# Hybrid decoder trunk on 8 cores: layer 0's weights cast on chip, whole-chunk scores, paired LayerNorm sums, states' decays on GpSimd

## The chip, the cores and the metric

One Trainium2 chip, one program on its 8 cores, no communication between them. The time is the device time of the slowest core in microseconds (us). The engines in the text: PE (TensorE, matmuls), DVE (VectorE), ACT (ScalarE), POOL (GpSimd), SP (SyncE, which only issues transfers here), and the 16 DMA engines of a core. A difference of under 0.3% (about 8 us) can't be told from none.

## The reference, cut to what matters

Two layers. Layer 0 runs SSD heads (Mamba-2) and RG-LRU channels off one input projection, layer 1 runs GLA and HGRN2 heads the same way. Each layer is `h = LN(alpha*h + mixer(h))`, then `h = LN(alpha*h + sqrelu_mlp(h))`, with D = 1024 and D_FF = 4096. Eight prompts of 16 meta + 2048 tokens, and 128 decode samples of 8 tokens with states of their own, which come in and go out. The lines that the change touches:

```python
# LayerNorm
mu = jnp.mean(xf, -1); var = jnp.mean(jnp.square(xf - mu), -1)
# GLA / HGRN2, per chunk
scores = jnp.einsum('nbthk,nbshk->nbhts', qv * jnp.exp(b - b_ref), kv * jnp.exp(b_ref - b))
scores = jnp.where(causal, scores, 0.0)
o, s_next = q_c @ s, s * jnp.exp(bl_c)[..., None] + jnp.einsum('bshk,bshv->bhkv', k_c, v_c)
# SSD, per chunk
s = s * jnp.exp(bl_c)[..., None, None] + jnp.einsum('bsgN,bsghp->bghpN', b_c, xd_c * te_c[..., None])
```

All products run in bf16 on PE, with f32 sums, so the f32 weights have to be cast once.

## The kernel before, in words

**Tiling.** Each core takes one prompt and 16 samples. Channels lie on the 128 partitions, tokens along the free dimension. `WIDTH` (L22) gives the passes: four of 512 tokens and one of 144 (the last 16 prompt tokens, then 16 samples x 8 tokens), first through layer 0 (p = 0 to 4), then through layer 1 (p = 5 to 9). Between the layers the activations go through DRAM (`hsp`). A pass is a mixer, a LayerNorm ("m"), an MLP and a LayerNorm ("f"). The MLP of pass p is interleaved with the mixer of pass p+1, so only pass 0's mixer has no MLP beside it, and pass 9's MLP has no mixer.

**Order.** Every engine's instructions are written out as words in `ORDER` (L199), one text per queue; `order_of` (L654) turns them into (kind, pass, index, part). Each engine works strictly in that order, and a wait stops all that stands behind it on its queue. PSUM banks are assigned by the digits of `BANKS`. The kinds are: cv/z/s1/s2/s3/bt/cb/gn (SSD), rg1/rg2 (RG-LRU), c0a to c5 (the units of layer 1: 4 GLA and 8 HGRN2 heads, 12 a pass), op (the output projection), lsm/lsf (LayerNorm sums), p1/p2 (MLP), sv (SSD sample states, pass 4, 8 units), su (GLA and HGRN2 sample states, pass 9, 16 units).

**Weights.** 126 pieces of 128 x 2048: A (26, mixer 0), B (32, MLP 0), C (36, mixer 1), D (32, MLP 1). They lie in DRAM as f32. `wc` on POOL's queue (L2398 to L2403) casts a piece by a DMA from `wts` to `wbf` (DRAM to DRAM, f32 to bf16), up to 8 under way. `wm` and `wf` on SP's queue (L1082 to L1096) load a bf16 piece of 512 KB into a ring of 5 (mixer) or 4 (MLP) slots, once the cast of it has landed and PE has done with the slot's last piece. Each pass loads its pieces anew: 310 loads of `wm`, 320 of `wf`.

**LayerNorm sums.** For each of 8 channel tiles DVE writes `h`; POOL casts it to bf16 (`lnx`, L2495 to L2502), PE adds it up with a matrix of ones (part x, L1333), ACT squares it (`lnq`), PE adds that up (part s).

**Scores.** Part s of c2 (L1399): per chunk of 128 tokens two matmuls of 64 columns, which leave out the block that the causal mask clears. DVE multiplies by the mask as it copies the rest (c2 of DVE).

**Sample states.** The states of one unit (128 x 2048 f32, 1 MB) are loaded by SP (`si`, L1120) into one of two buffers `Sn` (the free half of an h buffer, and one of its own). Four times PE multiplies into a bank (parts a to d) and DVE does `state = state*decay + bank`, sequence by sequence, 16 (or 8) SCALAR_TENSOR_TENSOR a unit (L1931); SP stores (`so`, L1127). The next-but-one `si` waits until the store has landed. A bf16 copy of the old states, which c4 and s3 read, comes by a second, casting DMA on POOL's queue (`sx`, L2426). `bm` and `km` on DVE spread B and k over the sequences (128 x 2048, bf16). `fresh` (L1045) holds back the first use of a new layout of buffers, among others until op 7 of the pass before.

**Code that a sentence can't say:**

```python
        def wm_at(p, q):
            g = mixer_piece(p, q)
            return wm[g % RM], sem["wm%d" % (g % RM)], 16 * (g // RM + 1)
                    elif kind == "wc":                         # POOL, L2398
                    e.dma_start(out=wbf[piece], in_=wts[piece]).then_inc(sem["wc%d" % (number % NCAST)], 16)
```

The matmul instructions all have line L1161 in the profile, DVE's SCALAR_TENSOR_TENSOR L1931, its TENSOR_TENSOR L1923, POOL's TENSOR_TENSOR L2370, ACT's ACTIVATE L1512 and L1515, since helpers issue them; tiles tell them apart.

Of the kernel before, what the change touches and what calls it, by code (L numbers as in the profile page):

```python
# [6 lines left out]
F32 = mybir.dt.float32  # L7
# [29 lines left out]
RM = 5  # L37
# [51 lines left out]
def steps(key, p, i):  # L89
# [111 lines left out]
dt.0 s1.0.g0 s1.0.g1 s2.0.e s1.1.g0 s1.1.g1 dt2.0.t dt2.0.e s2.1.e s1.2.g0 s1.2.g1 s2.2.e s1.3.g0 cv.0 cv.1 cv.2 cv.3 bt.0 cv.4 bt.1 cv.5 cb.0 cb.1  # L201
cv.6 z.0 s1.0.x cv.7 s1.1.x s2.0.u s3.0.y s2.1.u s3.0.i z.1 s3.1.i z.2 s3.1.y s1.3.g1 cv.8 s2.3.e z.3 s1.2.x cv.9 s1.4.g0 s2.2.u s1.3.x s3.2.i s2.3.u
s1.4.g1 s3.3.i s3.2.y s2.4.e s1.5.g0 s1.5.g1 s2.5.e z.4 z.5 cv.10 s3.3.y z.6 s1.4.x cv.11 s1.6.g0 gn.0 s2.4.u s3.4.y s1.6.g1 s2.6.e z.7 s3.4.i s1.5.x
s1.7.g0 s1.7.g1 s2.5.u s3.5.y cv.12 s3.5.i s1.6.x s2.7.e cv.13 s2.6.u rg1.0.g0 s3.6.i s1.7.x rg1.0.g1 cv.14 s2.7.u s3.6.y cv.15 rg1.1.g0 s3.7.i cv.16
cv.17 rg1.1.g1 s3.7.y cv.18 rg1.0.i0 rg1.0.r0 rg1.2.g1 rg1.0.r1 rg1.0.i1 gn.1 cv.19 rg1.1.i0 rg1.1.r0 rg1.1.i1 rg1.1.r1 rg1.2.g0 rg1.3.g1 rg1.3.g0
rg1.2.i0 rg1.2.r0 rg1.2.r1 rg1.2.i1 rg1.3.r0 rg1.3.r1 rg1.3.i1 rg1.3.i0 op.0 op.1 op.2 op.3 op.4 dt.0 lsm.0.s op.5 lsm.1.s lsm.2.s lsm.0.x lsm.1.x
lsm.3.s op.6 lsm.4.s lsm.2.x lsm.3.x s1.0.g0 lsm.4.x lsm.5.s op.7 dt2.0.t dt2.0.e lsm.6.s lsm.5.x lsm.6.x s1.0.g1 lsm.7.s cv.0 cv.1 lsm.7.x s2.0.e
s1.1.g0 cv.2 cv.3 s1.1.g1 s2.1.e s1.2.g0 bt.0 cv.4 z.0 cv.5 bt.1 z.1 cb.0 cv.6 cb.1 cv.7 s1.0.x s2.0.u s1.1.x s3.0.i s2.1.u s1.2.g1 s3.1.i s2.2.e
# [12 lines left out]
p1.17 p1.18 s1.7.g0 s1.7.g1 s2.6.e cv.12 s1.6.x s2.7.e s1.7.x s2.6.u s3.6.y s2.7.u p1.19 s3.6.i p1.20 s3.7.y p1.21 s3.7.i z.4 p1.22 z.5 p1.23 p1.24
# [398 lines left out]
def passes_of(kind):  # L620
# [14 lines left out]
    if kind == "wc":  # L635
        return [0, 1, 2, 3]
# [3 lines left out]
def banks_of(kind, p, i, part):  # L640

    last = p in LASTS
    if kind in ("lsm", "lsf"):
        return [part] if i == 0 else []
# [27 lines left out]
def has_item(kind, p, i):  # L672
    if kind in ("wm",):
        return i < (A_PIECES if p < 5 else C_PIECES)
# [2063 lines left out]
```

## Time and profile before

| | |
|---|---|
| median of 3 runs | 2796.41 us (2794.18 to 2801.65) |
| the profiled execution, its own time | 2792.99 us |
| span of its slowest core (others 2774.0 and up) | 2791.1 us |
| PE busy, share of the span | 2422.4 us, 87% |
| DVE, ACT, POOL busy | 65%, 59%, 23% |
| moved by DMA | 512.24 MB, mean 184 GB/s |
| HBM read, written | 552.42 MB, 111.35 MB |

How to read it: the page comes from one execution, on its slowest core. Busy PE time is modelled and includes slow clocks, so it is no measure of PE at its peak; DMA's share is the mean busy share of the core's 16 DMA engines.

### The profile page before, as it was taken

The numbers are of one execution on the slowest core, as the hardware profiler recorded it, in microseconds if no ns is written. First come the engines' busy times: TensorE is split into PE (matmuls) and PEld (weight loads), VectorE is DVE, ScalarE is ACT, GpSimd is POOL, SyncE is SP. The second block draws the span as 40 slices with busy tenths as digits, with TensorE's granted clock in tenths as the row PEclk, the third lists the DMA queues.
The fourth block names the chain that finished last, engine by engine and source line by source line (L and its number), as shares of the span: only waits on it lengthen the run. The fifth ranks groups of instructions, "written<-read, shape, count | busy, mean of one in ns | idle before, by whom it ended". The sixth has DMA issues, their size and how long they took to land.

```text
span 2791.1 us, 52264 instructions; the slowest of 8 cores (2774.0 to 2791.1 us)
## 1 busy us (share of the span) xinstructions
PE 2422.4 (87%) x15116; PEld 1278.2 (46%) x15116; DVE 1826.1 (65%) x3561; ACT 1638.0 (59%) x2927; POOL 648.0 (23%) x954
## 2 busy tenths in 40 slices
PE   4664699899889998798999999999999999989956
PEld 2321254344334443344556555545554555444545
DVE  4774697578676977577677466636565747565673
ACT  2365466555675566426798487727784759554542
POOL 2244133412361235112212111111122002110110
PEclk9886799899999999899999999999999999999978
DMA  9999987776797998787646644445344443589987
GB/s 147 168 152 165 157 168 159 166 182 158 181 205 167 209 196 177 216 238 253 191 167 198 196 137 158 148 126 183 129 137 144 171 138 123 161 251 284 298 288 251
DMA packets 125731, 512.24 MB, mean 184 GB/s; under 512 B 14080, under 2 KB 14608, under 8 KB 116240
## 3 DMA queue, kind: packets, MB, share of 16 engines
q1 hardware_dynamic: 101808, 420.04, 48.4%
q0 software_dynamic: 23648, 88.87, 22.9%
q8 instruction: 132, 2.16, 0.3%
q14 instruction: 143, 1.17, 0.2%
HBM read 552.42 MB, written 111.35 MB: 238 GB/s over the span
## 4 chain that ended last, share of the span: by engine, by line
PE 50%; DMA 15%; DVE 14%; issue 8%; ACT 8%; POOL 3%; another core or an unknown queue 1%; DVEq 1%; ACTq 0%; POOLq 0%; SPq 0%
PE bank L1161 49%; DMA wm_s<-wbf 5%; DMA wf_s<-wbf 4%; DVE xc L1931 3%; DMA wbf<-wts 3%; DVE h L1931 2%; ACT L1510 2%; DVE xc L1928 1%; DVE bp L1934 1%; DVE Sx L1931 1%; DVE h L1923 1%; DVEq L709 1%; POOL Y L2370 1%; DVE Sxg L1931 1%
## 5 line engine op out<-in xcount | busy, mean ns | idle before, releaser
L1161 PE MATMUL bank<-hbx_s,wm_s 128*128 128x512 bf16 (+1 forms) x3040 | 647.0, 363 | 57.5 <-DMA wm_s<-wbf 44.1
L1161 PE MATMUL bank<-hbm_s,wf_s 128*128 128x512 bf16 (+1 forms) x2560 | 520.4, 358 | 26.3 <-DMA wf_s<-wbf 12.4
L1161 PE MATMUL bank<-hid_s,wf_s 128*128 128x512 bf16 (+1 forms) x2560 | 507.7, 353 | 16.3 <-DMA wf_s<-wbf 11.1
L1161 PEld LDWEIGHTS bank<-hbx_s,wm_s 128*128 128x128 bf16 x3040 | 283.5, 101 | 351.8 <-issue 106.5
L1510 ACT ACT_TABLE_LOAD x296 | 379.8, 1283 | 99.3 <-PE bank L1161 63.8
L1161 PEld LDWEIGHTS bank<-hbm_s,wf_s 128*128 128x128 bf16 x2560 | 236.6, 100 | 267.6 <-issue 50.5
L1161 PEld LDWEIGHTS bank<-hid_s,wf_s 128*128 128x128 bf16 x2560 | 231.5, 98 | 256.1 <-issue 35.6
L1512 ACT ACTIVATE rl<-bank 128x512 f32<-128x512 f32 (+1 forms) x320 | 168.2, 532 | 192.2 <-PE bank L1161 172.2
L1161 PE MATMUL bank<-yT_s,wm_s 128*128 128x512 bf16 (+1 forms) x1280 | 249.4, 356 | 32.8 <-POOL yT_s L2370 27.5
L1931 DVE SCALAR_TENSOR_TENSOR h<-h,bank 128x512 f32<-128x512 f32 (+1 forms) x160 | 97.0, 608 | 220.6 <-PE bank L1161 220.2
L1923 DVE TENSOR_TENSOR hid_s<-bank,rl 128x512 bf16<-128x512 f32 (+1 forms) x256 | 148.2, 591 | 130.8 <-ACT rl L1512 117.7
L1931 DVE SCALAR_TENSOR_TENSOR xc<-u,pcol_s,xc 128x512 f32<-128x512 f32 (+2 forms) x288 | 177.1, 615 | 30.9 <-DVE xc L1928 0.5
L1161 PEld LDWEIGHTS bank<-yT_s,wm_s 128*128 128x128 bf16 x1280 | 119.0, 100 | 158.2 <-issue 41.0
L1161 PE MATMUL bank<-wm_s,hbx_s 128*128 128x128 bf16 (+3 forms) x1728 | 145.0, 242 | 0.5 <-DVE h L1931 0.3
L1512 ACT ACTIVATE lnqm<-h 128x512 bf16<-128x512 f32 (+1 forms) x80 | 43.6, 564 | 152.1 <-DVE h L1931 76.6
L1161 PEld LDWEIGHTS bank<-wm_s,hbx_s 128*128 128x128 bf16 (+1 forms) x1728 | 123.7, 99 | 18.8 <-issue 6.2
L2512 POOL CAST ktb<-kf 128x512 bf16<-128x512 f32 (+1 forms) x60 | 41.8, 696 | 295.4 <-DVE kf L1923 199.4
L2370 POOL TENSOR_TENSOR kte<-kf,E 128x512 bf16<-128x512 f32 (+1 forms) x72 | 61.7, 864 | 203.2 <-DVE kf L1923 115.4
L2502 POOL CAST lnxm<-h 128x512 bf16<-128x512 f32 (+1 forms) x80 | 49.5, 632 | 251.8 <-DVE h L1931 133.8
L1928 DVE TENSOR_SCALAR xc<-u,pcol_s 128x512 f32<-128x512 f32 (+1 forms) x96 | 66.4, 691 | 58.6 <-ACT u L1515 33.3
L2506 POOL TENSOR_SCALAR kf<-kf,dcol_s 128x512 f32<-128x512 f32 (+1 forms) x40 | 45.0, 1124 | 234.4 <-ACT lf L1512 231.9
L1931 DVE SCALAR_TENSOR_TENSOR h<-h,dcol_s,bank 128x512 f32<-128x512 f32 (+1 forms) x80 | 53.1, 668 | 65.0 <-PE bank L1161 64.2
(264 smaller groups left out, 3961.8 us busy)
## 6 DMA issues: line engine op xcount, KB each, us to landing
wf_s<-wbf SPq DMA_DIRECT2D x320, 512.0 KB, 5.3
wm_s<-wbf SPq DMA_DIRECT2D x310, 512.0 KB, 6.5
wbf<-wts POOLq DMA_DIRECT2D x126, 512.0 KB, 13.0
h<-hin SPq DMA_DIRECT2D x4, 2048.0 KB, 21.0
hsp<-h SPq DMA_DIRECT2D x4, 2048.0 KB, 12.3
h<-hsp SPq DMA_DIRECT2D x4, 2048.0 KB, 10.3
y_o<-h SPq DMA_DIRECT2D x4, 2048.0 KB, 8.1
h<-st_gh SPq DMA_DIRECT2D x8, 1024.0 KB, 11.0
```

What stands on the lines that cost most here:

```text
L709: self.e.wait_ge(sem, v)
L1161: return e.matmul(out, lhsT=lhsT, rhs=rhs, start=start, stop=stop)
L1510: e.preload_act_table_set(TABLES[want])
L1512: return e.activation(out=out, in_=in_, func=func, **kw)
L1923: return e.tensor_tensor(out=out, in0=a, in1=b, op=op)
L1928: return e.tensor_scalar(out=out, in0=a, scalar1=s1, scalar2=s2, op0=op0, op1=op1)
L1931: return e.scalar_tensor_tensor(out=out, in0=a, scalar=s, in1=b, op0=op0, op1=op1)
L1934: return e.tensor_tensor_scan(out=out, data0=d0, data1=d1, initial=init, op0=ALU.mult, op1=ALU.add)
L2370: return e.tensor_tensor(out=out, in0=a, in1=b, op=op)
L2502: e.tensor_copy(out=lnx[s][i % 2][:, 0:n], in_=h_of(p)[:, i, :]).then_inc(me, 1)
L2506: e.tensor_scalar(out=kf, in0=kf, scalar1=dc("noml", i - 4), scalar2=dc("oml", i - 4), op0=ALU.mult, op1=ALU.add).then_inc(me, 1)
L2512: e.tensor_copy(out=V["ktb"][:, :], in_=V["kf"][:, :]).then_inc(me, 1)
```

## The change

- `st` on POOL's queue loads an f32 piece of A or B (1 MB) into a staging buffer: four for A (both halves of the h buffer of pass 1, and the two halves of `hid_s`), two for B (the h buffer only). `ca` casts it into the ring slot, on ACT for even pieces and on DVE for odd ones, and pass 0 works from that slot. `wb` on SP stores the bf16 slot to `wbf`, from where passes 1 to 4 load it as before. C and D are still cast by `wc`.
- A slot is cast into only when its last piece has been used by PE and its store has landed. The h of pass 1 is loaded only after the last two casts of B.
- The 68 `wc` of C and D now all stand in POOL's order within passes 1 to 3 (19, 30 and 19); before, 43 of all 126 `wc` stood within pass 0, and 27, 26 and 30 in the next three.
- Scores: one matmul of 128 columns a chunk in place of two of 64.
- LayerNorm sums: POOL adds two tiles of `h` (f32) into one bf16 `lnx`; PE's part x runs for the odd tiles only.
- Sample states: POOL multiplies the unit's 128 x 2048 by its decays in one TENSOR_TENSOR; DVE adds the bank, 512 columns at a time, 4 a unit. `bm` and `km` move to POOL. In pass 9 the bf16 copy is made by ACT from the loaded f32 states (`sx`), so it needs the unit's `si`; in pass 4 it stays a DMA.
- `fresh` no longer waits for op 7 of the pass before.
- `ORDER` and `BANKS` are written anew for all queues.

```diff
+def cast_engine(q):
+    return "act" if q % 2 == 0 else "dve"
...
+        stage = [h32[1][:, 0:2048], h32[1][:, 2048:4096]]
+        stage += [nc.alloc_sbuf_tensor_at("stage%d" % j, [128, 2048], F32, offset=hid_at + 8192 * j) for j in range(2)]
...
+                elif kind == "wb":
+                    piece = FIRST["ab"[p]] + i
+                    number = back_number[piece]
+                    w.wait_ge(*cast_done(piece))
...
+                    e.dma_start(out=wbf[piece], in_=slot[:, :]).then_inc(sem["wb%d" % (number % NCAST)], 16)
                 elif kind == "hl":
-                    if p < 2:
-                        w.wait_ge(*at("pe_cv", 0, 8 if p == 0 else 19, "x"))
+                    if p == 0:
+                        w.wait_ge(*at("pe_cv", 0, 8, "x"))
+                    elif p == 1:
+                        w.wait_ge(*cast_done(A_PIECES + F_PIECES - 2))
+                        w.wait_ge(*cast_done(A_PIECES + F_PIECES - 1))
...
-                        mm(PS[b][:, 0:n], onesb, lnx[s][i % 2][:, 0:n], i == 0, i == 7).then_inc(me, 1)
+                        mm(PS[b][:, 0:n], onesb, lnx[s][i // 2 % 2][:, 0:n], i == 1, i == 7).then_inc(me, 1)
...
-                        if last:
-                            ins = mm(PS[b][0:nn, a:a + nn], kt[:, a:a + nn], qt[:, a:a + nn], True, True)
-                        else:
-                            mm(PS[b][:, a + 64:a + 128], kt[:, a:a + 128], qt[:, a + 64:a + 128], True, True)
-                            ins = mm(PS[b][0:64, a:a + 64], kt[:, a:a + 64], qt[:, a:a + 64], True, True)
+                        ins = mm(PS[b][0:nn, a:a + nn], kt[:, a:a + nn], qt[:, a:a + nn], True, True)
...
+                elif kind == "ca":
+                    k = i + (A_PIECES if p else 0)
+                    j, use = staged(k)
+                    w.wait_ge(sem["st%d" % j], 16 * (use + 1))
+                    ring, depth = (wf, RF) if p else (wm, RM)
+                    if i >= depth:
+                        for s, v in (mlp_done_with if p else mixer_done_with)(i - depth):
+                            w.wait_ge(s, v)
+                        w.wait_ge(*in_dram(FIRST["ab"[p]] + i - depth))
+                    copy(ring[i % depth][:, :], stage[j][:, :]).then_inc(me, 1)
...
+                elif kind == "sx":
+                    if i >= 2:
+                        w.wait_ge(*at("pe_c4", 9, (i - 2) // 2 if i < 10 else i - 6, "o"))
+                    w.wait_ge(sem["si%d" % (i % 2)], 16 * (4 + i // 2 + 1))
+                    copy(V["SbS"][i % 2][:, :], V["Sn"][i % 2][:, :]).then_inc(me, 1)
...
+                elif kind == "st":
...
+                    e.dma_start(out=stage[j][:, :], in_=wts[FIRST["ab"[p]] + i]).then_inc(sem["st%d" % j], 16)
...
+                elif kind == "su":
...
+                    tt(o, o, V["eb"][u % 2][:, c:c + m].unsqueeze(2).broadcast_to([128, m, 2048 // m]), ALU.mult).then_inc(me, 1)
...
-                    e.tensor_copy(out=lnx[s][i % 2][:, 0:n], in_=h_of(p)[:, i, :]).then_inc(me, 1)
+                    tt(lnx[s][i // 2 % 2][:, 0:n], h_of(p)[:, i - 1, :], h_of(p)[:, i, :], ALU.add).then_inc(me, 1)
```

## Rows read from the trace of the kernel before

**Rows 1.** Stretches of the span: busy us by engine, granted clock, DMA share, GB/s

```profile
core 0: us, PE busy (x) PEld busy (x) DVE busy (x) ACT busy (x) POOL busy (x), PEclk, DMA share, GB/s
0.00:252.00 252.00, 131.25 (x607) 60.79 (x608) 161.67 (x280) 122.96 (x188) 96.65 (x137) 0.81 1.00 157
...
252.00:545.00 293.00, 251.74 (x1242) 117.60 (x1241) 200.05 (x331) 155.93 (x255) 90.37 (x123) 0.90 0.87 163
...
1570.00:1860.00 290.00, 283.46 (x1840) 154.93 (x1838) 172.11 (x304) 195.71 (x336) 43.49 (x57) 0.99 0.46 149
...
2440.00:2700.00 260.00, 211.37 (x1610) 118.59 (x1607) 162.60 (x388) 132.87 (x283) 40.63 (x74) 0.90 0.94 278
```

**Rows 2.** DMA issues, 0 to 400 us: count, KB, median us to landing

```profile
wbf<-wts POOLq DMA_DIRECT2D x58, 512.0 KB, 44.6
wm_s<-wbf SPq DMA_DIRECT2D x39, 512.0 KB, 16.9
```

**Rows 3.** Timeline of PE: start, us, what, [idle before]; pass 0's op and MLP

```profile
251.68 19.86 PE L1161 MATMUL bank<-yT_s,wm_s 128*128 128x512 bf16 x80 [25.84 <-POOL yT_s L2370]
...
350.19 2.89 PE L1161 MATMUL bank<-hbm_s,wf_s 128*128 128x512 bf16 x8
```

**Rows 4.** DMA queues of the whole span: packets, MB, share of 16 engines

```profile
q1 hardware_dynamic: 101808, 420.04, 48.4%
q0 software_dynamic: 23648, 88.87, 22.9%
```

**Rows 5.** Groups by form on DVE and ACT: copies from f32 to bf16

```profile
L1988 DVE CAST bsp<-CB 80x512 bf16<-80x512 f32 x4 | 1.9, 463 | 0.8 <-DVE CB L1934 0.6
...
L1512 ACT ACTIVATE lnqm<-h 128x512 bf16<-128x512 f32 x64 | 38.8, 625 | 132.1 <-PE bank L1161 69.5 <-DVE h L1931 62.4
...
L1515 ACT ACTIVATE Sb<-Sx 128x384 bf16<-128x384 f32 x32 | 16.6, 520 | 32.5 <-DVE Sx L1931 32.5
```

**Rows 6.** Timeline of PE in pass 7: one unit's scores, and what follows

```profile
1924.32 1.18 PE L1161 MATMUL bank<-qt,ktb 128*128 128x64 bf16 x8
1925.43 3.63 PE L1161 MATMUL bank<-hid_s,wf_s 128*128 128x512 bf16 x16
1928.89 0.39 PE L1161 MATMUL bank<-cb_s,kte 128*128 128x128 bf16 x4
1929.12 3.62 PE L1161 MATMUL bank<-hid_s,wf_s 128*128 128x512 bf16 x16
```

**Rows 7.** Groups by form on PE: LayerNorm sums of 512 columns

```profile
L1161 PE MATMUL bank<-lnxf,cb_s 128*128 128x512 bf16 x64 | 22.6, 383 | 4.2 <-POOL lnxf L2502 4.2
```

**Rows 8.** Groups on DVE and POOL: pass 9's states and km, POOL's products

```profile
L1931 DVE SCALAR_TENSOR_TENSOR Sng<-Sng,eb,bank 128x128 f32<-128x128 f32 (+1 forms) x96 | 30.7, 385 | 0.8 <-DMA Sng<-st_gh 0.5 <-PE bank L1161 0.2
...
L1923 DVE TENSOR_TENSOR km<-ktok,cb_s 128x2048 bf16<-128x2048 bf16 x12 | 27.4, 2284 | 1.0 <-ACT ktok L1515 1.0
...
L2370 POOL TENSOR_TENSOR Y<-Y,zs 128x512 f32<-128x512 f32 x32 | 42.5, 1328 | 16.4 <-DVE zs L1931 11.6 <-POOL Y L2370 4.7
...
L2370 POOL TENSOR_TENSOR Y<-Y,zs 128x144 f32<-128x144 f32 x8 | 6.3, 796 | 12.6 <-DVE zs L1931 12.0 <-POOL Y L2370 0.6
```

**Rows 9.** Timeline of SP and PE, pass 9: first and last state load, op

```profile
2442.35 0.33 SPq L1126 DMA_DIRECT2D h<-st_gh  x1
...
2718.05 0.34 SPq L1126 DMA_DIRECT2D Sng<-st_gh  x1
...
2702.48 5.53 PE L1161 MATMUL bank<-yT_s,wm_s 128*128 128x144 bf16 x48
```

**Rows 10.** DMA issues of the span: states of pass 9, us to landing

```profile
h<-st_gh SPq DMA_DIRECT2D x8, 1024.0 KB, 11.0
...
gh_s<-h SPq DMA_DIRECT2D x8, 1024.0 KB, 9.7
```

**Rows 11.** Timeline at 118 us: an operation of DVE beside one of POOL

```profile
118.48 1.64 DVE L1928 TENSOR_SCALAR xc<-u,pcol_s 128x512 f32<-128x512 f32 x1 [7.98 <-POOL Y L2370]
...
118.57 1.26 POOL L2370 TENSOR_TENSOR Y<-Y,zs 128x512 f32<-128x512 f32 x1 [0.20 <-POOL Y L2370]
```

More of the change, by code:

```diff
@@ L163, in steps @@
         return "g0 g1 y0 y" if gla else "g0 y"
+    if key in ("pool_lsm", "pool_lsf"):
+        return "c" if i % 2 else ""
+    if key in ("pe_lsm", "pe_lsf"):
+        return "x | s" if i % 2 else "s"
     if key == "pool_ts":
@@ L205 @@
[L205 to L208, printed above, removed]
@@ L635, in passes_of @@
     if kind == "wc":
-        return [0, 1, 2, 3]
+        return [2, 3]
+    if kind in ("st", "ca", "wb"):
+        return [0, 1]
     return list(range(10))
@@ L643, in banks_of @@
     if kind in ("lsm", "lsf"):
-        return [part] if i == 0 else []
+        return [part] if i == (1 if part == "x" else 0) else []
     if kind == "c4":
@@ L672, in has_item @@
 def has_item(kind, p, i):
-    if kind in ("wm",):
-        return i < (A_PIECES if p < 5 else C_PIECES)
-    if kind == "wc":
+    if kind == "wm":
+        return p > 0 and i < (A_PIECES if p < 5 else C_PIECES)
+    if kind == "wf":
+        return p > 0
+    if kind in ("wc", "st", "ca", "wb"):
         return i < (A_PIECES, F_PIECES, C_PIECES, F_PIECES)[p]
@@ L821, in build @@
         hbm_s = put("hbm_s", 4096, BF16)
+        hid_at = place[0]
         hid_s = put("hid_s", 8192, BF16)
@@ L989, in deep, with staged, cast_done, cast_before @@
             return t[:, :].rearrange("p (k j) -> p k j", k=16)
+        stage = [h32[1][:, 0:2048], h32[1][:, 2048:4096]]
+        stage += [nc.alloc_sbuf_tensor_at("stage%d" % j, [128, 2048], F32, offset=hid_at + 8192 * j) for j in range(2)]
+        def staged(k):
+            if k < A_PIECES:
+                return k % 4, k // 4
+            j = (k - A_PIECES) % 2
+            return j, len(range(j, A_PIECES, 4)) + (k - A_PIECES) // 2
+        def cast_done(k):
+            p, q = (0, k) if k < A_PIECES else (1, k - A_PIECES)
+            return at(cast_engine(q) + "_ca", p, q, "c")
+        def cast_before(k):
+            if k < A_PIECES:
+                return cast_done(k - 4) if k >= 4 else None
+            if k >= A_PIECES + 2:
+                return cast_done(k - 2)
+            return cast_done(max(g for g in range(A_PIECES) if g % 4 == k - A_PIECES))
+        back_number, back_value, backs = {}, {}, [0] * NCAST
+        for kind, p, i, part in order["sp"]:
+            if kind == "wb":
+                j = len(back_number)
+                back_number[FIRST["ab"[p]] + i] = j
+                backs[j % NCAST] += 16
+                back_value[j] = backs[j % NCAST]
+        def in_dram(piece):
+            if piece in back_number:
+                return sem["wb%d" % (back_number[piece] % NCAST)], back_value[back_number[piece]]
+            return sem["wc%d" % (cast_number[piece] % NCAST)], cast_value[cast_number[piece]]
         cast_number, cast_value, casts = {}, {}, [0] * NCAST
```

917 lines of the change are left out of this document (472 added, 445 removed), and 32 rows, old and new, of tables (BANKS, FIXED).

## The prediction

> **What bounds the kernel now.** I read the stretches of the span first, cut at the output projections of the passes [rows 1]. Three kinds of stretch show. In layer 1 (1570 to 1860 us, one of three alike) PE is busy 283.46 of 290 us at a granted clock of 0.99, DMA 0.46: PE is the bound, and a matmul taken out is time won. From 0 to 252 us, the mixer of pass 0, PE has 131 us of work, at a clock of 0.81, while DMA stands at 1.00; in the next 293 us PE has 252 us, DMA 0.87. From 2440 to 2700 us, pass 9's mixer, DMA stands at 0.94 again and PE at 211 of 260 us.
>
> Then the DMA views. Up to 400 us a cast lands 44.6 us after its issue and a load of a bf16 piece 16.9 us [rows 2]. Casts that run ahead for the MLP crowd the queues on which pass 0 waits. Its mixer doesn't end on a transfer, though: PE idles 25.84 us ahead of the first op, for POOL's last RG-LRU product [rows 3]. So both the transfers and the chain through DVE, ACT and POOL set that stretch.
>
> **The price of a piece.** The plain queue moved 420.04 MB in 48.4% of 2791.1 us, 1351 us, or 3.22 us per MB; the casting queue 88.87 MB (as written) in 639 us, 7.19 us per MB [rows 4]. A piece of 0.524 MB cost 3.77 us of all 16 engines to cast and 1.69 to load, 5.46 together. After, it is loaded as 1.049 MB of f32, 3.37 us at the plain price, and stored, 1.69: 5.06. No row shows an f32 load on POOL's queue; 3.77, a cast of the same source, is the dear end, and then nothing is saved. I take 3.37, as the engines cast nothing. Over 58 pieces that is 23 us of DMA time. The order of the transfers matters more.
>
> **First mixer.** Up to its last cv it needs 18 pieces, 91 us of DMA, with some 13 us of pieces ahead and 14 us of activations: about 120 us in a stretch whose 252 us were full. Then DVE is the next thing late. It had 161.67 us of work in the stretch [rows 1] and gets 13 casts. A cast of 512 columns took 463 ns on it [rows 5]; four times that, 1.85 us, is the upper end for 2048, 1.1 the lower; I take 1.5, together 20 us. On ACT 384 columns took 520 ns: 2.8 us for 2048 if all of it scales, 1.5 if half is fixed; I take 1.9, together 25 us on its 123. DVE then has 181 us of work; at 80% busy (it was 64%) that is 226 us in place of 252: 25 us won. Bounds: nothing, and 55 (DVE nearly full). A cast waits for PE to be done with the slot and for the store of its last piece; behind it stand the conv of the next channel on DVE, the u of the next on ACT, so a late store (16.9 us to land, five slots) stops the chain too. That is why I stay at 80%.
>
> **Second mixer, first MLP.** The B pieces, before cast ahead of need, fall due here: 32 x 5.06 = 162 us, 27 for the rest of A, 44 for pass 1's loads, 21 for activations, 72 for 19 casts of layer 1: 326 us of DMA. Six B pieces (30 us) fit into the first stretch's free time, which leaves 296 where 255 stood. The casts of layer 1 are not urgent. I take 288 us for the stretch, 5 won; bounds 25 lost and 30 won. The h of pass 1 now waits for the last cast of B; on DVE the last p2 and four convs of pass 2 stand ahead of its first reader, so I cost that at nothing; without that cover it is a 2 MB load, 7 us. Passes 2 and 3 keep their length: their DMA shares fall a little, and they are near PE's bound.
>
> **Scores.** Eight matmuls of 64 columns hold PE from 1924.32 to 1925.43, 1.11 us, where four of 128 columns hold it 0.23 us [rows 6]. 12 units in 4 passes, 48 in all: 48 x 0.88 = 42 us. If each of the new four costs what one of the eight does (0.139 us), it is 48 x 0.55 = 27. The nearest row has the new shape exactly, so 42, of which I count 38, as PE idles for 2% of these passes.
>
> **LayerNorm sums.** 64 matmuls of 512 columns in part x of "f" [rows 7], and as many in "m", become 32 each; 16 of 512 columns take 3.46 us (from 1925.43 to 1928.89) [rows 6], 0.216 each: 14 us, I count 12. POOL's one sum of two tiles costs 1.33 us [rows 8] where two casts stood, and ends a little later; next to other PE work that is hidden, but not at the end of pass 9 (0.5 us, twice).
>
> **Pass 9's states.** Sixteen casting loads go: 16 x 3.77 = 60 us of DMA off 244. DVE loses `km` (27.4 us) and gets 4 adds a unit for products of 30.7 us per eight units [rows 8]. POOL gets 16 + 12 operations of 2048 columns. From 144 to 512 columns its product grew from 796 to 1328 ns, by which 2048 take 3.5 us, four times 1328 is 5.3; I take 4.5, 126 us on top of 41 in 260 [rows 1]. The turn of a buffer is the chain to watch: 16 units, two buffers; from the first load to the last 275.7 us for seven turns, 39.4 each [rows 9]. The new turn: load 11.0 [rows 10], ACT's copy 1.9, product 4.5, four adds 2.8 (0.7 each, about the f32 form of DVE), store 9.7 [rows 10]: 30, and 3 for waits in order, 33. The last unit's state is now needed by its c4 and so by the op. 7 x 33 = 231 after 2442 the last load is issued, 13 later copied, and 4 later its c4 and c5 are done: 2690, where the op began at 2702.48 [rows 9]. 12 us won; bounds 30 won (PE's 211 us) and 36 lost (a turn of 40). Pass 4 has half the units and keeps its `sx`: half, 6 us. The waits for op 7 that `fresh` drops are in these two terms. `bm` is two operations.
>
> **The sum** against the profiled execution's 2792.99: 25 + 5 + 38 + 12 + 12 + 6 = 98, 2695. The median of the runs lies 3.4 above that execution: **2698 us**.
>
> **Rivals.**
> (1) *The state chain of pass 9 ends up slower than before.* Place: POOL's product, in the turn of two buffers, behind `km`, `ktb` and `kte` of other units. For it: a TENSOR_SCALAR on DVE took 1.64 us when it ran into a product of POOL, to just past that product's end [rows 11]; with products of 4.5 us such stops last three times as long, on DVE and, in return, on POOL. The op shifts by 7t - 244 us for a turn of t; from 47 us on it eats the other 86 us. At 55 us: 2796 - 86 + 141 = 2851. Against: it needs 25 us of queueing in a turn of 30. Chance 0.07. The Trainium skill, "SBUF — State Buffer", section "SBUF: two separate sides", says that the port pair of VectorE and GpSimd is an exclusive lock held for a whole instruction; by that rule the trace's 1.64 us is just such a block.
> (2) *Two staging buffers are too few for B.* Place: st, ca, slot, in turn. A load lands after 16.9 us while DMA is full [rows 2], with cast and waits 20 us for two pieces, 10 a piece; 26 pieces then take 260 us where the MLP had 195, from 350.19 [rows 3] to 545: 65 us, of which half hides behind pass 1's mixer. First two stretches together 20 lost, not 30 won: 2748. For it: 1.00 of DMA [rows 1]; against: 1 MB alone needs only 3.4 us. Chance 0.18. The same page of the Trainium skill, in the box on "DVE blocks DMA", has an f32 copy on VectorE hold up the descriptors of transfers issued from GpSimd, which is this pairing; no run here shows it yet.
> (3) *The first two stretches come to PE's bound.* 55 + 30 in place of 30: 2643. Chance 0.14.
> (4) *Layer 1 gives half back*, as ACT and DVE (196 and 172 us busy of 290) become late: 25 less, 2723. Chance 0.13.
> (5) *The change doesn't do what it says for DMA*: f32 loads at 3.77, and all of it offset: 2796. Chance 0.03.
> The forecast has 0.45, within 25 us.
>
> **Numbers.** The range takes in the forecast, (3), (4) and (2): 2635 to 2775. Below it lies little, above it (1) and (5). Within 0.3% of before (8 us) is what can't be told from no change: 0.03. Slower: (1) and a bad (2), 0.08. Faster 0.89.
>
> **What would show it.** Right: the first op of pass 0 near 227 us; `qt,ktb` with 4 matmuls a unit in 0.23 us; half the `lnx` matmuls; layer 1's passes near 280 us; no `SbSg` from DMA; last `si` near 2673 minus what was won before. Wrong: casts that wait for stores and PE idle behind them; a second stretch over 300 us; POOL's products over 6 us, or pass 9's turn over 40 us.

## The result, and the profile after

The changed kernel takes 2825.95 us (median of 4 runs, 2824.37 to 2831.34), the kernel before beside it 2796.73: ratio 1.0100, 95% interval 1.0074 to 1.0125. It is 28 us slower; 98 won were forecast. Some executions of every kernel run with one die at a lower clock and some per cent longer; all ratios here compare the others alone. In the profiled execution core 1 is the slowest (2822.2 us); the view of the cores gives

```profile
core 0: 2799.7 us, clock 0.934
...
die 0 (median of its cores): 2806.2 us, clock 0.932
die 1 (median of its cores): 2817.2 us, clock 0.933
```

I read core 0 of each kernel, as ahead of the prediction. It was the slowest core before and is the second fastest now: it shows 9 us of the loss (2791.1 to 2799.7), the medians of the dies 22 and 30 (from 2784.0 and 2787.5). How the loss falls on the stretches is the same on cores 3 and 5; sizes in us of the whole are taken from the runs' ratios, at 2790 us to the whole. The stretches of the changed kernel, cut at the starts of the ops (output projections) of passes 0, 1 and 2, then one pass of layer 1 and pass 9:

```profile
core 0: us, PE busy (x) PEld busy (x) DVE busy (x) ACT busy (x) POOL busy (x), PEclk, DMA share, GB/s
0.00:247.00 247.00, 125.99 (x595) 58.37 (x606) 173.42 (x291) 143.36 (x199) 90.35 (x122) 0.80 0.58 182
247.00:584.00 337.00, 251.01 (x1165) 112.77 (x1189) 211.87 (x334) 181.99 (x266) 97.17 (x132) 0.86 0.72 202
584.00:922.00 338.00, 274.74 (x1332) 129.06 (x1358) 214.71 (x348) 171.11 (x275) 103.05 (x128) 0.91 0.82 179
1620.00:1897.00 277.00, 271.11 (x1909) 155.36 (x1938) 164.32 (x307) 181.94 (x324) 43.09 (x43) 1.00 0.55 179
2453.00:2709.00 256.00, 222.39 (x1685) 124.11 (x1712) 152.07 (x300) 156.27 (x299) 122.71 (x78) 0.96 0.82 273
```

Against [rows 1]: the first stretch is as long as it was (247 us for 252), although its DMA share fell from 1.00 to 0.58. The second takes 337 us where it took 291, and the third, which I had left alone, 338 where it took 285. Where the ops start in each kernel (first matmul of yT_s with wm_s, core 0; each row is read from PE's timeline):

| kernel | op 0 | op 1 | op 2 | op 3 | op 4 | op 5 | op 8 | op 9 |
|---|---|---|---|---|---|---|---|---|
| before | 252 | 543 | 828 | 1096 | 1351 | 1546 | 2414 | 2702 |
| changed | 247 | 584 | 922 | 1180 | 1436 | 1620 | 2453 | 2709 |
| e1, all cast by DMA | 250 | 546 | 882 | 1143 | 1408 | 1593 | 2428 | 2684 |
| e2, B cast by DMA | 249 | 554 | 895 | 1158 | 1431 | 1614 | 2448 | 2704 |
| e3, layer 1's casts later | 250 | 555 | 906 | 1173 | 1432 | 1615 | 2449 | 2703 |
| e4, scores alone | 247 | 530 | 818 | 1078 | 1335 | 1524 | 2372 | 2659 |
| e5, scores and sums, old order | 246 | 526 | 808 | 1074 | 1326 | 1516 | 2360 | 2645 |
| e8, old order in passes 0 to 3 | 247 | 528 | 813 | 1083 | 1353 | 1537 | 2371 | 2630 |
| e10, old order to pass 4 | 247 | 532 | 821 | 1088 | 1339 | 1549 | 2383 | 2640 |
| e9, e8 with staged weights | 291 | 643 | 936 | 1208 | 1473 | 1657 | 2491 | 2746 |

So 94 us are lost by op 2; from there to op 9 87 are won: 20 up to op 5, 35 from op 5 to op 8 (833 us for 868) and 32 from op 8 to op 9 (256 for 288).

The rows come from one execution each, on several chips. The kernel before takes 2797 us beside the changed one, 2786 beside e1 to e4 and 2783 to 2784 beside the others, and e4 and e5, executed again, had op 5 at 1516 and 1529 where the table has 1524 and 1516. A single entry is uncertain by 10 us or more against another row; what is read here is the length of a stretch, or a ratio.

The chain of waits of the changed kernel in the MLP of pass 0 (start, length, what):

```profile
410.11 1.23 DVE wf_s L2056
411.44 0.49 issue
411.95 7.61 DMA h<-wts
419.86 1.24 DVE wf_s L2056
421.20 0.49 issue
421.70 13.04 DMA h<-wts
434.90 1.25 DVE wf_s L2056
```

Cast, issue, load, cast: the turn of a staging buffer, as rival (2) had it. The waits of that turn, 300 to 680 us (us in total, times, longest):

```profile
POOL h L2468 <- DVE wf_s L2056: 50.4, 11, 9.8
...
DVE wf_s L2056 <- DMA h<-wts: 40.4, 9, 9.9
POOL h L2468 <- ACT wf_s L1578: 34.4, 9, 10.4
```

and its transfers there (count, KB each, median us from issue to landing):

```profile
h<-wts POOLq DMA_DIRECT2D x30, 1024.0 KB, 12.8
wbf<-wf_s SPq DMA_DIRECT2D x32, 512.0 KB, 12.4
wbf<-wts POOLq DMA_DIRECT2D x24, 512.0 KB, 17.0
```

That is what the profile tells by itself, and a story could end here: two staging buffers, 13 us a load. The experiments say that it is only a part.

### The profile page after: what moved, and what is told of

The parts are those of the page before. It is cut to its first block, busy times and chain, and to the rows that moved or that the text cites. A ratio compares the mean times of both kernels' runs of the same rounds, so it can differ in the third digit from the quotient of the medians.

```text
span 2822.2 us, 51387 instructions; the slowest of 8 cores (2798.4 to 2822.2 us)
## 1 busy us (share of the span) xinstructions
PE 2375.5 (84%) x14844; PEld 1248.9 (44%) x14844; DVE 1831.9 (65%) x3352; ACT 1688.0 (60%) x2949; POOL 779.2 (28%) x896
## 4 chain that ended last, share of the span: by engine, by line
PE 51%; DVE 16%; DMA 11%; issue 9%; ACT 9%; POOL 2%; DVEq 1%; ACTq 0%; SPq 0%; POOLq 0%
PE bank L1228 50%; DVE xc L2009 3%; DMA h<-wts 3%; ACT L1573 3%; DMA wm_s<-wbf 3%; DVE h L2009 2%; DMA wf_s<-wbf 2%; DMA hbx_s<-hin 1%; DVE xc L2006 1%; DVE Sx L2009 1%; DVE h L2001 1%; DVE bp L2012 1%; DVEq L721 1%; DVE Sxg L2009 1%; POOL kte L2432 1%
## 5 line engine op out<-in xcount | busy, mean ns | idle before, releaser
L1228 PEld LDWEIGHTS bank<-hid_s,wf_s 128*128 128x128 bf16 x2560 | 237.4, 100 | 271.6 <-issue 50.2
L2604 POOL TENSOR_SCALAR kf<-kf,dcol_s 128x512 f32<-128x512 f32 (+1 forms) x40 | 52.5, 1312 | 253.2 <-ACT lf L1575 253.2
L2432 POOL TENSOR_TENSOR lnxm<-h 128x512 bf16<-128x512 f32 (+1 forms) x40 | 45.7, 1149 | 226.2 <-DVE h L2009 197.6
L1578 ACT ACTIVATE u<-bank 128x512 f32<-128x512 f32 (+1 forms) x120 | 54.2, 473 | 85.6 <-PE bank L1228 66.5
L2432 POOL TENSOR_TENSOR lnxf<-h 128x512 bf16<-128x512 f32 (+1 forms) x40 | 47.0, 1174 | 202.3 <-DVE h L2009 196.6
```

Of the source, the lines that this page charges most:

```text
L1228: return e.matmul(out, lhsT=lhsT, rhs=rhs, start=start, stop=stop)
L1578: return e.activation(out=out, in_=in_, func=AF.Copy)
L2432: return e.tensor_tensor(out=out, in0=a, in1=b, op=op)
L2604: e.tensor_scalar(out=kf, in0=kf, scalar1=dc("noml", i - 4), scalar2=dc("oml", i - 4), op0=ALU.mult, op1=ALU.add).then_inc(me, 1)
```

## The experiments

Theory 1: a B piece in f32 can be fetched only when a staging buffer and a ring slot are free, so DMA's idle time before 350 us isn't used, and the pieces come in turn (coupling). Theory 2: the casts on DVE and ACT delay the mixer of pass 0. Theory 3: DMA is crowded from 400 to 600 us by casts of layer 1. A fourth came with the first run: the order of work that the change wrote anew for every queue costs time by itself.

**e1, all weights cast by DMA, new order.** What the diff did to the weights is undone in the code; PE's, DVE's and ACT's orders stay as changed, less the casts.

```diff
     if kind == "wc":
-        return [2, 3]
-    if kind in ("st", "ca", "wb"):
-        return [0, 1]
+        return [0, 1, 2, 3]
...
-            if p == 0:
-                return (wm[g % RM],) + cast_done(q)
```

SP's loads of passes 0 and 1 stand in the order in which PE frees their slots, POOL's casts behind the same neighbours as before.

> The changed kernel with only the weights' way put back: all 58 pieces of layer 0 are cast by DMA into the DRAM copy and loaded as bf16; scores, LayerNorm sums and pass 9's states stay as changed. All theories expect the first op of pass 0 near 250 us, as in both kernels, and the stretch from it to the op of pass 1 back from 372 to about 283 us. If the weights' way costs 90 us and the rest wins 69: 2796 - 69 = 2727, within 15. If the weights' way also won something in later stretches (fewer casting transfers, 110 MB of queue 0 against 89), this run loses that and ends at 2740 or above.

Measured: ratio 1.0021 (1.0004 to 1.0037). Far from the 2727 us of the expectation (ratio 0.975): in this order the weights' way is worth 1.0100 - 1.0021, 22 us. The stretch from op 0 to op 1 is nearly back (296 us; before 291, and the changed kernel's is 337 in its trace, not the 372 of the expectations of e1 and e2), but that from op 1 to op 2 takes 336, with no staging left in it. All three theories were short of a cause.

**e2, only B by DMA.** A stays staged; `wc` for pieces of pass index 1, `st`, `ca` and `wb` for 0.

> The changed kernel with only the MLP's 32 pieces (B) of layer 0 put back to casts by DMA into DRAM; the mixer's 26 (A) still come as f32 over staging buffers. Theory 1 (coupling: a B piece as f32 can't be fetched before its ring slot and one of two staging buffers are free, so the DMA's idle time from 100 to 350 us can't be used, and from 350 us on the pieces come one behind the other): B casts run ahead again, second stretch 280 to 300 us in place of 372, total 2735 to 2755. Theory 2 (the casts on DVE, ACT and POOL queues delay the mixer of pass 0 too): the first op of pass 0 comes no earlier than 250 us although DMA has room. If A's staging on its own is worth something, the first op comes before 245.

Measured: ratio 1.0061 (1.0036 to 1.0085), where the expectation had 2735 to 2755 us. The stretch from op 0 to op 1 takes 305 us in place of 337, just above the 280 to 300 of theory 1, but the next takes 341. The first op starts at 249 us: with A staged (here, changed), with all by DMA (e1), it is the same within 3 us. So A's way neither frees nor delays the first mixer; it costs some 11 us (1.0061 against 1.0021, uncertain by 8) elsewhere.

**e3, layer 1's casts later.** The 14 words `wc` ahead of the last `st` of B in POOL's order are moved behind it (here the first of them; a line break is left out).

```diff
-cv.12.h wc.0 cv.13.t1 cv.13.h st.11 st.12 wc.1 st.13
+cv.12.h cv.13.t1 cv.13.h st.11 st.12 st.13
```

> The changed kernel; only the 14 casts of layer 1's weights that stand in POOL's queue between B's staging loads are moved behind the last of these (each piece is still cast well before pass 5 needs it). Theory 1 (coupling of B's pieces in turn): the turn is shortened only by what the landing of a load shortens; 0 to 25 us won, 2800 to 2826. Theory 3 (crowding: DMA at 0.92 to 1.00 from 400 to 600 us because 14 x 3.77 = 53 us of casts lie there): the landing of h<-wts falls from 13 us toward 6, 40 to 55 us won, 2771 to 2786.

Measured: ratio 1.0082 (1.0066 to 1.0098), 5 us better than the changed kernel at the most likely, which the intervals don't tell from nothing. Its transfers, 300 to 680 us:

```profile
h<-wts POOLq DMA_DIRECT2D x30, 1024.0 KB, 9.6
wbf<-wf_s SPq DMA_DIRECT2D x32, 512.0 KB, 4.2
```

The crowding was real: a load lands in 9.6 us, a store in 4.2, and op 1 starts 29 us earlier. But op 2 is only 16 earlier and op 4 only 4: the casts are left to the next passes (16 are issued from 300 to 680 us, for 24 in the changed kernel). What was won there is given back.

**e12, half of B's loads left out.** Each staged load of B brings 1024 of 2048 columns; the other half of each piece is left out.

```diff
+                    m = 1024 if p else 2048
-                    e.dma_start(out=stage[j][:, :], in_=wts[FIRST["ab"[p]] + i])
+                    e.dma_start(out=stage[j][:, 0:m], in_=wts[FIRST["ab"[p]] + i][:, 0:m])
```

> The changed kernel, but each of the 32 staged loads of the MLP's pieces brings only the first 1024 of its 2048 columns (the rest of the piece is left out, the casts and stores are whole): 16.8 MB less to move, 54 us of all 16 engines at the plain price of 3.22 us per MB. If B's turn is set by what DMA has to carry, the op of pass 1 starts 30 to 55 us earlier than in the changed kernel (584 us on core 0), and the whole is 2770 to 2796. If it is set by waits in order (ring slots freed by PE, casts in the queues of ScalarE and VectorE): 0 to 15 us earlier, total above 2810.

Measured: ratio 1.0054 (1.0034 to 1.0074), op 1 at 567, 17 us earlier. Between the two: 54 us of transfer fewer, some 13 us of time won. Op 2 starts at 907, 340 us behind op 1, as in the changed kernel: there the bytes don't matter.

**e4, whole-chunk scores alone** on the kernel before.

```diff
-                            mm(PS[b][:, a + 64:a + 128], kt[:, a:a + 128], qt[:, a + 64:a + 128], True, True)
-                            ins = mm(PS[b][0:64, a:a + 64], kt[:, a:a + 64], qt[:, a:a + 64], True, True)
+                        ins = mm(PS[b][0:nn, a:a + nn], kt[:, a:a + nn], qt[:, a:a + nn], True, True)
```

> The kernel before with one part of the change: whole-chunk scores (one 128-column matmul a chunk for two of 64). By the prediction's price 38 us won (48 units x 0.88 us, less 2 per cent of idle): 2758; by the low price of 27 us: 2769. A rival: PE isn't the bound of these passes to the last microsecond, and half is lost to waits: 2775.

Measured: ratio 0.9904 (0.9883 to 0.9925), and when repeated beside e5:

> The same kernel as the run with whole-chunk scores alone, beside the next one on the same chip: ratio 0.988 to 0.993 again.

0.9915 (0.9890 to 0.9939). 24 to 27 us won. That is the low price's number, but not its reason. In e4's trace four matmuls of 128 columns hold PE as briefly as the prediction took them to:

```profile
1932.05 0.39 PE L1161 MATMUL bank<-qt,ktb 128*128 128x128 bf16 x4
1932.27 1.91 PE L1161 MATMUL bank<-wm_s,hbx_s 128*128 128x256 bf16 x16
```

From their start to that of what follows it is 0.23 us, the median of the 36 units between op 5 and op 8, for 1.12 before. So 30 to 32 us of matmuls are gone there, yet the stretch takes 848 us (850 in the second execution) for 868, 20 less. PE waits for the rest: between these ops its waits for other engines and DMA add up to 32.8 us (31.8) for 20.3. Two of them, before and in e4 (us in total, times, longest):

```profile
PE bank L1161 <- POOL kte L2370: 4.0, 5, 1.4
PE bank L1161 <- ACT Sbg L1512: 2.6, 6, 0.6
```

```profile
PE bank L1161 <- POOL kte L2366: 6.4, 9, 1.4
PE bank L1161 <- ACT Sbg L1508: 5.5, 10, 1.4
```

**e5, scores and paired sums, old order.** e4, with `lsm` and `lsf` of even tiles gone from POOL's order and from PE's part x, each sum of two tiles as in the change.

```diff
-                    e.tensor_copy(out=lnx[s][i % 2][:, 0:n], in_=h_of(p)[:, i, :]).then_inc(me, 1)
+                    tt(lnx[s][i // 2 % 2][:, 0:n], h_of(p)[:, i - 1, :], h_of(p)[:, i, :], ALU.add).then_inc(me, 1)
```

> The kernel before, in its own order of work on every queue, with two parts of the change: whole-chunk scores and the LayerNorm sums of pairs. Its layer 0 has the same operations as the run of the changed kernel with all casts by DMA (that one took from the first op of pass 0 to that of pass 5 some 1343 us, before 1294); only the order written out for the queues differs. If that new order costs layer 0 about 50 us (it starts the MLP of pass 1 late and leaves the op of pass 1 with no MLP work beside it), this run takes 1280 to 1294 there. If the paired sums or something else common to both costs the 50 us, it takes 1330 or more. Total: scores alone measured 27 us, the sums by the prediction 12 to 14 more: 2796 - 40 = 2756 by the runs' median, ratio 0.986.

> Whole-chunk scores and paired LayerNorm sums in the old order, again. The prediction counts 12 us for the sums (ratio 0.004 below the run before in this list); the first comparison gave 0.0008 above it, with an interval of 0.003 either side. If the matmuls taken out lie beside idle time of PE: no difference.

Measured: 0.9912 (0.9884 to 0.9940) and 0.9922 (0.9894 to 0.9951), both times within 0.001 of e4 (the second time on the same chip): the paired sums give nothing that can be measured. The interval of the difference, 0.004 either side, leaves room for 8 us won, hardly for 12. But e5's layer 0 has the operations of e1's, and from op 0 to op 5 it takes 1270 us where e1 takes 1343. That speaks for the order.

**e8, the old order in passes 0 to 3.** The code of e1; on each queue first the items of the old order up to the `dt` of pass 4 and all that they need, then the rest in the new one (on PE no item changes its side of that cut). That moves the words of all queues, POOL's casts too. PE's order around op 1, the new one first (-), then the old (+), cut, with the parts of the words left out where one stands alone:

```diff
-p2.8 dt.0 p2.9 p2.10 lsf.1.x op.0 op.1 op.2 dt2.0.t dt2.0.e s1.0.g1 s2.0.e p2.11 s2.1.e s1.0.g0 p2.12 lsf.3.x op.3 op.4 p2.13 p2.14 lsf.5.x p2.15
-lsf.7.x op.5 cv.0 cv.1 cv.2 cv.3 bt.0 bt.1 cb.0 op.6
...
-cv.8 cv.9 s3.1.i s1.3.g0 p1.0
+p2.11 dt2.0.t dt2.0.e s2.0.e lsf.1.x op.0 op.1
...
+op.7 lsm.6.s cv.0 lsm.7.x lsm.7.s cv.1 p2.12 cv.2 p2.13 bt.0 cv.3 p2.14 cv.4 p1.0 p1.1 p2.15
```

> The changed kernel with all weights cast by DMA, and for passes 0 to 3 of layer 0 the order of work of the kernel before; from pass 4 on the changed kernel's order, with pass 4's and pass 9's states as changed. If the loss of layer 0 is the order's: the op of pass 5 starts near 1540 or earlier (before 1546, changed kernel 1620), and all that layer 1 wins (75 us between the ops of pass 4 and pass 9) stays: 2796 - 14 - 75 = 2707, ratio 0.968. If the 50 us belong to something that stays in this kernel (paired sums, states' decays): 2760, ratio 0.987.

Measured: 2736.58 us, ratio 0.9828 (0.9793 to 0.9863). It does the same work as e1 and takes 54 us less (1.0021 against 0.9828). Op 5 starts at 1537, as expected, but the total isn't the 2707 (0.968) of the expectation: that added 75 us of layer 1, read on core 0, which before was the slowest core. What the new order does, in e1's timeline of PE (the first op 1 matmuls, a wait of the mixer, and the first p1 of pass 1), and in its stretches:

```profile
546.26 10.52 PE L1217 MATMUL bank<-yT_s,wm_s 128*128 128x512 bf16 x47
...
645.03 1.09 PE L1288 MATMUL bank<-cm_s,xc 128*128 128x128 f32 x4 [10.46 <-DVE xc L1998]
...
664.82 2.41 PE L1217 MATMUL bank<-hbm_s,wf_s 128*128 128x512 bf16 x7 [2.21 <-DVE ebs L1998]
```

```profile
546.00:882.00 336.00, 276.47 (x1333) 130.60 (x1358) 213.62 (x346) 168.83 (x272) 99.31 (x120) 0.90 0.68 158
...
600.00:665.00 65.00, 40.25 (x196) 20.27 (x200) 53.04 (x91) 35.73 (x59) 16.02 (x26) 0.76 0.64 106
```

The changed kernel has the same hole, its first p1 of pass 1 118 us behind the first op 1 matmul at 584:

```profile
638.00:703.00 65.00, 39.12 (x199) 19.04 (x204) 53.04 (x90) 36.15 (x60) 15.99 (x25) 0.82 0.76 143
```

```profile
702.11 2.35 PE L1228 MATMUL bank<-hbm_s,wf_s 128*128 128x512 bf16 x7 [2.99 <-DVE ebs L2009]
```

The same of e8 as of e1:

```profile
527.63 7.07 PE L1260 MATMUL bank<-yT_s,wm_s 128*128 128x512 bf16 x32 [0.42 <-POOL yT_s L2464]
...
578.14 3.61 PE L1260 MATMUL bank<-hbm_s,wf_s 128*128 128x512 bf16 x15 [0.30 <-ACT hbm_s L1607]
```

```profile
528.00:813.00 285.00, 256.26 (x1290) 120.90 (x1314) 201.70 (x332) 169.14 (x268) 96.45 (x120) 0.97 0.79 185
...
560.00:625.00 65.00, 62.46 (x320) 29.49 (x325) 53.92 (x91) 37.59 (x63) 12.89 (x25) 1.00 0.74 172
```

In the new order MLP 1 starts 119 us behind the first op matmul, in the old one 51. The new one puts the last p2 of MLP 0 between the parts of op 1, whose last matmuls start 74 us behind the first (26 in the old one), and has used up MLP 0 by then, so that for 65 us PE has only mixer work, 40 us of it, and at a granted clock of 0.76; the old one runs op 1 in one go, keeps four p2 and starts p1 early: 62 us of work at 1.00. No transfer is the reason: between the first op 1 matmul and the first p1 PE's waits in e1 are for VectorE, ScalarE and GpSimd, the longest 10.46 us, and none is for DMA.

**e10, the old order up to pass 4, with pass 4's states as before.**

```diff
-    "pe_bt": "b", "pe_cb": "c", "pool_bm": "m", "pool_sv": "g", "pool_su": "g",
+    "pe_bt": "b", "pe_cb": "c", "dve_bm": "m", "pool_su": "g",
```

> All weights cast by DMA; the order of the kernel before for passes 0 to 4 with pass 4's states as before (the decay in VectorE's scalar_tensor_tensor), then the changed kernel's order with pass 9's states as changed; whole-chunk scores and paired sums. In the run with the old order for passes 0 to 3 alone, pass 4 in the new order took 270 us from op to op, in the old order with the old states 252. If pass 4's part of the change loses, this run takes 12 to 18 us less than that one: 2718 to 2725, ratio 0.973 to 0.979. If the 18 us were only shifted work of neighbouring passes: the same, ratio 0.983. The prediction's 6 us won by pass 4's states would make it 6 us slower, 0.985.

Measured: ratio 0.9840 (0.9823 to 0.9856), the same as e8. From op 3 to op 4 it takes 251 us for e8's 270, from op 4 to op 5 210 for 184: shifted work. Pass 4's states and order neither win nor lose. Against e5 (0.9912, 0.9922) e8 and e10 are 20 to 26 us faster. Between the ops of passes 8 and 9 they take 259 and 257 us where e5 takes 285, from op 5 to op 8 834 both where e5 takes 844 (849 when executed again), and up to op 5 they are 8 to 33 us later. So most of it is pass 9, with its states on GpSimd and its new order together: no run has one without the other.

**e9, staged weights in the old order.** e8 with the staging of the changed kernel. Each cast stands, on its engine, about a third of the way from the item that frees its slot to the one that needs it.

> The previous kernel of this list with one thing more: layer 0's weights come as f32 over the staging buffers, are cast on ScalarE and VectorE into the rings and stored, as in the changed kernel, in the old order of work with the casts put between the items by their slots. It differs from the previous one by the weights' way alone. By the first runs (all by DMA against the changed kernel: 0.8 per cent) the weights' way costs 22 us: 2729, ratio 0.976. If the coupling is worse in an order that doesn't expect it (h of pass 1 can only be loaded once the last two B pieces have left its memory, and the op of pass 1 needs it): 60 us or more, ratio 0.99. If the weights' way is a win once the order suits: below 2700.

Measured: 2857.22 us, ratio 1.0257 (1.0209 to 1.0304): 120 us more than e8. 44 of them lie ahead of op 0, where the changed kernel loses none; I put those down to where A's casts stand, which no run tests. The stretch to op 1 takes 352 us in place of 281. In the new order, which itself costs 54 us, staging costs 22 more: 76 together, less than the 120 here. With staged weights the new order is thus 44 us better than this old one: what an order costs depends on the way of the weights.

**e13, the late h alone.** h of pass 1 can be loaded only when B's last pieces have left its memory. e8 with that wait and without the staging:

```diff
                         w.wait_ge(*at("pe_cv", 0, 8 if p == 0 else 19, "x"))
+                        if p == 1:
+                            w.wait_ge(*at("pe_p2", 0, 11, "o"))
```

> The kernel with the old order for passes 0 to 3 and all casts by DMA (ratio 0.983), with one wait more: the load of pass 1's h (2 MB) is held back until PE has done p2 11 of pass 0, which is when the last B piece's slot comes free in a staged kernel, and stands in SP's queue behind the load of B piece 27. This prices the late h alone. If the late h is what an order must be rebuilt around: p2 11 ends near 525 us, the load lands 15 to 30 us later, VectorE's first add of the op of pass 1 waits, and the op of pass 2 starts 15 to 30 us later than 813; total 15 to 30 us more, ratio 0.989 to 0.994. If it is covered, as the prediction took it: 0 to 5 us, ratio 0.983 to 0.985.

Measured: ratio 0.9836 (0.9796 to 0.9875), as e8. The load and DVE's first add behind it:

```profile
526.89 0.33 SPq L1210 DMA_DIRECT2D h<-hin  x1
```

```profile
536.77 1.28 DVE L2043 SCALAR_TENSOR_TENSOR h<-h,bank 128x512 f32<-128x512 f32 x2 [8.79 <-DMA h<-hin]
```

DVE waits 8.79 us; op 2 starts at 821 for 813, and by op 9 it is 2632 for 2630: covered, as the prediction had it. In the changed kernel the same load is issued only at 612.46, 28 us behind the first op 1 matmul, which e13 doesn't copy; but there too it is covered, as DVE's first add stands behind four convs:

```profile
648.25 1.29 DVE L2009 SCALAR_TENSOR_TENSOR h<-h,bank 128x512 f32<-128x512 f32 x2 [1.33 <-DMA h<-hin]
```

It waits 1.33 us for the load, 64 us behind the first op 1 matmul; in e1, whose h is early, the same add comes 63 us behind it.

## Why the prediction was wrong

The sum of the runs, where a per cent is 28 us: scores -25, paired sums 0, pass 9's states and the new order from pass 4 on -23 (together e8, -48); the new order of passes 0 to 3 +54 (e1 less e8); the weights' way in that order +22 (changed less e1): +28, as measured. That it adds up shows nothing by itself, as the terms are differences along one chain of runs. By the other way (e8, e9, changed) the weights' way costs 120 and the new order gives 44 back. The order's term is uncertain by 11 us and the weights' by 8, by the intervals of the two ratios that each is the difference of, some of them from different chips.

**Second mixer, first MLP: the step that failed.** I took 288 us for this stretch and put next to it "Passes 2 and 3 keep their length". It took 337, and the next 338 in place of 285. I had weighed transfers against a DMA budget and never the order text, most of which the diff replaces. The budget wasn't the bound: it asked for 296 us of DMA, and DMA was busy 0.72 of the 337, 243 us. 41 us of the first loss go with the weights' way (337 for e1's 296), through the turn of the staging buffers. The order decided the next one: 336 us in e1, with nothing staged, and 285 in e8. The sentence "Passes 2 and 3 keep their length" is the one that failed hardest: it put the new order at nothing, without a row for it. Rival (2) had the right place and about the right pace (20 us for two pieces; in the chain above a DVE piece, every second one, comes 10 and 15 us behind the last), but the price of 50 us was for the staging alone, and the hole behind op 1 was in no case of mine; so the range missed too.

**First mixer: 25 forecast, nothing measured.** Op 0 starts at 247 us, and so it does in e4 and e5 (247, 246), which stage nothing. DMA at 1.00 was no bound: freed down to 0.58, and to 0.37 from 100 to 200 us, it changed nothing. The row that I had in hand [rows 3] said it: PE waits for POOL's last product, and it still does, nearly as long (23.99 us for 25.84):

```profile
247.37 4.85 PE L1228 MATMUL bank<-yT_s,wm_s 128*128 128x512 bf16 x11 [23.99 <-POOL yT_s L2432]
```

I let DVE fill up from 64 to 80 per cent busy for no reason in the trace. It stands at 173 of 247 us, 70 per cent.

**Scores: 38 forecast, 24 to 27 measured in the old order.** The price of the matmuls was right: 0.23 us for four, as taken. What was off is the discount for idle time, 4 us ("as PE idles for 2% of these passes"): in the old order 12 of some 32 us came back as waits (e4). That 48 units at the low price of 0.55 us give 27 is chance. In the changed kernel, whose order is new in layer 1 too, the three passes from op 5 to op 8 win 35 us with only 16.6 us of such waits (20.3 before): as much as the full price of their 36 units, 32 us. The forecast held there; what the new order had to give for it was in no term.

**LayerNorm sums: 12 forecast, nothing measured.** The matmuls are half as many (some records are missing: 32 are issued, against the x64 of [rows 7]):

```profile
L1228 PE MATMUL bank<-lnxf,cb_s 128*128 128x512 bf16 x29 | 11.0, 379 | 8.2 <-POOL lnxf L2432 8.2
```

But PE now waits 8.2 us in front of them for POOL's sum (row of x32 below), for 4.2 before. Ahead of all matmuls of the LayerNorm sums it idles 20.5 us in e4, 26.1 and 24.2 in e5's two executions: 4 to 6 of the 14 us went there, the rest isn't traced. I had called POOL's longer operation hidden and PE's fewer matmuls won.

**Pass 9's states: 12 forecast, 26 to 29 measured from op 8 to op 9** (the changed kernel 256 us and e8 259, e5 285), together with the new order there. The terms, in the view of groups by line:

```profile
L2432 POOL TENSOR_TENSOR km<-ktok,cb_s 128x2048 bf16<-128x2048 bf16 x12 | 43.3, 3610 | 26.9 <-PE bank L1228 25.2 <-ACT ktok L1578 1.6
L2432 POOL TENSOR_TENSOR lnxf<-h 128x512 bf16<-128x512 f32 x32 | 43.2, 1349 | 119.6 <-DVE h L2009 113.9 <-PE bank L1228 5.6
...
L1578 ACT ACTIVATE wf_s<-h 128x2048 bf16<-128x2048 f32 x16 | 30.5, 1908 | 17.6 <-DMA h<-wts 17.6
L2432 POOL TENSOR_TENSOR Sng<-Sng,eb 128x2048 f32<-128x2048 f32 x8 | 29.3, 3664 | 10.8 <-ACT SbSg L1578 10.8
L2056 DVE CAST wf_s<-h 128x2048 bf16<-128x2048 f32 x16 | 20.7, 1293 | 40.9 <-DMA h<-wts 40.4 <-issue 0.5
L2001 DVE TENSOR_TENSOR Sng<-Sng,bank 128x512 f32<-128x512 f32 x32 | 20.5, 682 | 12.2 <-POOL Sng L2432 9.3 <-PE bank L1228 2.5 <-issue 0.2
```

POOL's product takes 3.6 to 3.7 us (4.5 taken, 3.5 the lower bound), the adds 0.68 (0.7), ACT's copy 1.9 (1.9), DVE's cast of a piece 1.2 to 1.3 (1.5). The loads of states into the second buffer, first and last:

```profile
2479.07 0.42 SPq L1193 DMA_DIRECT2D Sng<-st_gh  x1
...
2692.84 0.33 SPq L1193 DMA_DIRECT2D Sng<-st_gh  x1
```

Seven turns in 213.8 us, 30.5 each (33 forecast, 39.4 before [rows 9]), and the op 16 us behind the last load, where 17 were worked out. **Pass 4's states: 6 forecast, none found** (e8, e10).

**The price of a piece.** It was too dear by a little, as far as the queues of core 0 show it:

```profile
q1 hardware_dynamic: 101808, 420.04, 46.3%
q0 software_dynamic: 21344, 110.89, 18.9%
```

The casting queue's time fell from 639 to 529 us (18.9% of 2799.7) with 58 pieces as f32 and 16 state loads fewer. At 3.77 us a cast, 74 casts fewer are 279 us; the 58 f32 loads took the difference, 279 - 110 = 169, 2.9 us each (3.37 taken). Fewer us of DMA were no us of time.

**Rival (1)** didn't come: turns of 30.5 us, and POOL's products under 4.

**What stays open.** Why the new order leaves the hole behind op 1. It would follow if it was written for staged pieces and an h that land late, so that MLP 0 ends late; that is argued, not shown. e8 changes the words of all queues at once; that PE's are the ones that count is read from its timeline, no run changes them alone. What pass 9's states are worth without the new order of layer 1, and the reverse, no run tells. An order that keeps p2 12 to 15 for that place and still suits the staging wasn't tried. Nor is e9's placing of the casts more than one of many.

## What to carry to other kernels

Where a change rewrites an order of work, the order is a part of the change with a price of its own: look where each large block of PE work stands against the serial stretches (here LayerNorm, dt, the first convs), before pricing any transfer. The new order was no plain loss: it cost 54 us in passes 0 to 3 and goes with the full price of the scores in layer 1. Time taken off a busy engine comes back as waits where the order around it stays (12 us of some 32 in e4). A resource at 1.00 isn't the bound until a wait on it ends last; the chain behind it may be as long. And run the parts alone: the old order in passes 0 to 3, DMA's casts, whole-chunk scores, paired sums and, from pass 4 on, the new order with the states on GpSimd take 2736.58 us, ratio 0.9828, faster than both kernels.

## What the runs showed of the hardware

A VectorE operation that ran into a long product of GpSimd ended only when the product was done. Pass 9 of the changed kernel, VectorE's row and GpSimd's:

```profile
2693.35 2.95 DVE L2009 SCALAR_TENSOR_TENSOR qt<-qf,E 128x144 bf16<-128x144 f32 x1 [3.52 <-ACT E L1575]
```

```profile
2692.53 3.61 POOL L2432 TENSOR_TENSOR h<-h,eb 128x2048 f32<-128x2048 f32 x1 [2.48 <-ACT SbSg L1578]
```

The first ends at 2696.30, the second at 2696.14. In the kernel before this form of `qt` takes 0.30 to 0.41 us (8 of them). It is [rows 11] at twice the length. The Trainium skill, "SBUF — State Buffer", section "SBUF: two separate sides", places contention between engines on the port pair that VectorE and GpSimd share; by that rule, the trace agrees.

Whether the casts on VectorE hold up the loads that GpSimd issues stays open (instructions, ns shortest/median/longest, first and last start):

```profile
L2468 POOL DMA_DIRECT2D h<-wts x46: 527/564/657, 2.9 to 591.3; - x46
```

None took over 0.66 us, but none of the 58 issues of staged loads overlaps one of the 29 casts on VectorE, on core 0 or on cores 1, 3, 5 and 7: most stand behind the very cast that frees their buffer. The same page of the Trainium skill has, in the box on "DVE blocks DMA", an f32 copy on VectorE starve such transfers of descriptors; no run here puts the two side by side.
